# Dilated prompt attention: one head per unit with scaling on GpSimd, or two heads per unit with scaling on VectorE

**Profiler page.** One profiled execution on the slowest core, in us unless ns is written; L12 is line 12 of the kernel. 1 busy time (PEld: TensorE's weight loads), 2 busy tenths in 40 slices (PEclk: granted clock), 3 DMA queues, 4 the chain that ended last, 5 costly groups with the idle time before them and its releaser, 6 DMA issues. The chain is left out here.

```text
span 3651.9 us, 48433 instructions
## 1 busy us (share of the span) xinstructions
PE 3029.6 (83%) x20203; PEld 2740.1 (75%) x20203; DVE 1379.9 (38%) x2706; ACT 892.0 (24%) x1572; POOL 992.3 (27%) x457
## 2 busy tenths in 40 slices
PE   6665785977678899977978878889988788889998
PEld 6542675944468899977867767789966688879998
DVE  6663410078432422242644463321045211242224
ACT  4210220044112411132321231222122110342212
POOL 2220120034103533333322122233234000353331
PEclk9766897589669999988987788799988766999999
DMA  4102225341012222222200120013210320222221
GB/s 144 38 0 69 59 65 85 93 193 53 29 29 75 64 81 81 82 69 77 72 14 24 37 60 25 14 58 97 68 42 1 115 87 29 90 68 83 81 81 61
DMA packets 219654, 237.10 MB, mean 65 GB/s; under 512 B 40972, under 2 KB 186700, under 8 KB 218830
## 3 DMA queue, kind: packets, MB, share of 16 engines
q1 hardware_dynamic: 204734, 229.39, 20.4%
q10 hardware_dynamic: 14704, 4.63, 0.6%
HBM read 212.06 MB, written 48.35 MB: 71 GB/s over the span
## 5 line engine op out<-in xcount | busy, mean ns | idle before, releaser
L270 POOL TENSOR_TENSOR WRr<-WR,WH 128x2048 fp32r<-128x2048 f32 (+3 forms) x98 | 442.6, 4516 | 957.5 <-ACT WH L258 957.5
L2020 PE MATMUL PS<-HH,WRr 128*128 128x288 f32 x1152 | 343.1, 298 | 0.0
L410 PE MATMUL PS<-HH,WH 128*128 128x288 f32 (+1 forms) x928 | 278.7, 300 | 52.0 <-PEq L96 52.0
L410 PE MATMUL PS<-YTr,WRr 128*128 128x288 f32 x1024 | 304.6, 297 | 0.0
L410 PE MATMUL PS<-YTr,lt_WX 128*128 128x288 f32 x1408 | 281.8, 295 | 0.0
L410 PE MATMUL PS<-HTr,WH 128*128 128x288 f32 (+1 forms) x928 | 278.0, 300 | 0.0
L410 PE MATMUL PS<-HH,WRr 128*128 128x288 f32 (+1 forms) x928 | 278.0, 300 | 0.0
L258 ACT CAST WH<-WR 128x2048 fp32r<-128x2048 f32 (+3 forms) x98 | 180.4, 1842 | 386.9 <-DMA WR<-in_mlp_w 192.8
L2020 PE MATMUL PS<-HH,WH 128*128 128x288 f32 x768 | 228.6, 298 | 9.5 <-POOL HTr L2008 8.7
L410 PE MATMUL PS<-WH,HH 128*128 128x256 f32 (+3 forms) x760 | 219.6, 289 | 18.8 <-PEq L96 18.8
L410 PEld LDWEIGHTS PS<-YTr,lt_WX 128*128 128x128 f32 x1408 | 227.1, 188 | 0.1
(11 more groups left out here) (631 smaller groups left out, 6889.6 us busy)
## 6 DMA issues: line engine op xcount, KB each, us to landing
WR<-in_mlp_w SPq DMA_DIRECT2D x64, 1024.0 KB, 5.6
WR<-in_cd_w_in SPq DMA_DIRECT2D x34, 1024.0 KB, 5.4
out_dil_s<-in_cache_dil_kv SPq DMA_DIRECT2D x2, 7936.0 KB
WR<-in_ab_w_in SPq DMA_DIRECT2D x10, 1024.0 KB, 5.3
HT<-in_cache_dil_kv SPq DMA_DIRECT2D x16, 512.0 KB, 5.0
d_V<-in_cache_dil_kv SPq DMA_DIRECT2D x16, 512.0 KB, 5.0
past_rows<-in_cache_nsa_kv SPq DMA_DIRECT2D x16, 256.0 KB, 3.4
YT<-in_state_ssm ACTq DMA_DIRECT2D x16, 256.0 KB, 4.6
```

The source lines that it names most:

```text
L270: pool.tensor_tensor(K.WRr[:, n % RING, 0:used], K.WR[:, n % RING, 0:used], high_slot(K, i, used).bitcast(F32), ALU.subtract).then_inc(K.l ...
L410: last = pe.matmul(out, a, b, start=(n == 0), stop=(n == 3 * len(terms) - 1))
L2020: last = pe.matmul(out, a[:, k, c], h[:, k, x], start=(n == 0), stop=(n == 3 * KT - 1))
```

**Old kernel.**

- median of 3 executions: 3657.1 us (3653.39 to 3663.52)
- profiled execution, its own time: 3654.23 us
- its span: 3651.9 us
- busy over the span: TensorE 83%, VectorE 38%, ScalarE 24%, GpSimd 27%
- stretch 2655 to 2850 us (the stage of the change), busy: TensorE 160.3, VectorE 97.9, ScalarE 50.4, GpSimd 78.3 us
- granted TensorE clock in that stretch: 0.82

**Computes.**

```python
for gi, (win, dstep) in enumerate(DIL_PATTERNS):
    qg, kg, vg = dil[:, :, 0, gi], dil[:, :, 1, gi], dil[:, :, 2, gi]
    ...
    if is_prompt:
        o_g, lse_g = dilated_prompt(qg, kg, vg, win, dstep)
    ...
    outs.append(o_g)
    lses.append(lse_g)
wts = jax.nn.softmax(jnp.stack(lses), axis=0)
o_dil = jnp.sum(wts[..., None] * jnp.stack(outs).astype(jnp.float32), axis=0)
```

**Patch.** A unit becomes a pair of heads and a query tile (16 units). The two heads' scores lie in six banks, on the two row halves of the array, issued one after the other; their values go to the two column halves, into one bank. Each head keeps a softmax chain of its own. The scaling moves from GpSimd to VectorE. The transposes go through one bank in turns of two key blocks for both heads, and ScalarE makes all copies out of it, into four slots. Buffers for probabilities go from three to two.

```diff
@@ -2962,7 +2962,7 @@
                     DilatedMasks(nc, c2))
         KD = sb("d_K", [P, DG * HP, TOK])
         V = sb("d_V", [P, TT, DG * DW])
-        spare = sb("d_spare", [P, 1280])
+        spare = sb("d_spare", [P, 2048])
         KST = spare[:, 0:2 * DW].rearrange("p (s n) -> p s n", s=2)
         dilated_keys(nc, K, chunk + 2 * DG, KD, KST)
 
@@ -3056,14 +3056,16 @@
 
 def dilated_prompt_heads(nc, K, q_tiles, KD, V, spare):
 
-    units = [(h, i) for h in range(DH) for i in range(NT)]
+
+    HP = DH // 2
+    units = [(hp, i) for hp in range(HP) for i in range(NT)]
     N = len(units)
     work = K.HT[:].rearrange("p k n -> p (k n)")
-    SE = (work[:, 0:1280], work[:, 1280:2560], spare)
-    PT = work[:, 2560:5120].rearrange("p (s n) -> p s n", s=2)
+    SE = [work[:, 2560 * r:2560 * (r + 1)].rearrange("p (e n) -> p e n", e=2) for r in range(2)]
+    PT = spare[:, 0:2048].rearrange("p (s e n c) -> p s e n c", s=4, e=2, n=2)
     with ExitStack() as ctx:
-        nm = ctx.enter_context(nc.sbuf_tensor("f_nm", [P, 3], F32))
-        sm = ctx.enter_context(nc.sbuf_tensor("f_sm", [P, 3], F32))
+        nm = ctx.enter_context(nc.sbuf_tensor("f_nm", [P, 3, 2], F32))
+        sm = ctx.enter_context(nc.sbuf_tensor("f_sm", [P, 3, 2], F32))
 
         def pieces(i):
 
@@ -3077,9 +3079,11 @@
 
             return [(g, k) for g, _, a, b in pieces(i) for k in range(a // P, b // P)]
 
-        with stage(nc, "s_mm", "s_read", "nm_ready", "exp_done", "r_ready", "p_ready", "turned", "t_act", "t_dve",
-                   "pv_done", "y_out", "v_out", "dve_link") as (block, s_mm, s_read, nm_ready, exp_done, r_ready, p_ready,
-                                                               turned, t_act, t_dve, pv_done, y_out, v_out, dve_link):
+        turns = [(u, keys(i)[c:c + 2], c) for u, (_, i) in enumerate(units) for c in range(0, len(keys(i)), 2)]
+        first_turn = [next(t for t, (v, _, _) in enumerate(turns) if v == u) for u in range(N)] + [len(turns)]
+
+        with stage(nc, "s_mm", "s_read", "nm_ready", "exp_done", "p_ready", "turned", "t_out", "pv_done", "y_out",
+                   "dve_link") as (block, s_mm, s_read, nm_ready, exp_done, p_ready, turned, t_out, pv_done, y_out, dve_link):
             @block.sync
             def _(sp):
 
@@ -3098,122 +3102,110 @@
             @block.tensor
             def _(pe):
                 def scores(u):
-                    h, i = units[u]
-                    r = slice((h % 2) * HD, (h % 2 + 1) * HD)
-                    if u:
-                        pe.wait_ge(s_read, u)
+                    hp, i = units[u]
                     for g, _, a, b in pieces(i):
-                        last = pe.matmul(K.PS[:, g, 0:b - a], q_tiles[4 * g + h // 2][r, i * P:(i + 1) * P],
-                                         KD[r, 4 * g + h // 2, a:b], start=True, stop=True)
-                    last.then_inc(s_mm, 1)
-
-                def turn(u):
-                    n = len(keys(units[u][1]))
-                    pe.wait_ge(p_ready, u + 1)
-                    if u:
-                        pe.wait_ge(t_act, u)
-                        pe.wait_ge(t_dve, u)
-                    for k in range(n):
-                        last = pe.transpose(K.PSF[:, 1536 + k * P:1536 + (k + 1) * P], SE[u % 3][:, k * P:(k + 1) * P], K.ident[:])
+                        if u and g == 0:
+                            pe.wait_ge(s_read, 2 * u)
+                        for e in range(2):
+                            r = slice(e * HD, (e + 1) * HD)
+                            last = pe.matmul(K.PS[:, 2 * g + e, 0:b - a], q_tiles[4 * g + hp][r, i * P:(i + 1) * P],
+                                             KD[r, 4 * g + hp, a:b], start=True, stop=True)
+                        last.then_inc(s_mm, 1)
+
+                def turn(t):
+                    u, ks, c = turns[t]
+                    if c == 0:
+                        pe.wait_ge(p_ready, 2 * (u + 1))
+                    if t:
+                        pe.wait_ge(t_out, t)
+                    for e in range(2):
+                        for n in range(len(ks)):
+                            o = (2 * e + n) * P
+                            last = pe.transpose(K.PS[:, 6, o:o + P], SE[u % 2][:, e, (c + n) * P:(c + n + 1) * P], K.ident[:])
                     last.then_inc(turned, 1)
 
-                def values(u):
-                    h, i = units[u]
-                    out = K.PS[(h % 2) * HD:(h % 2 + 1) * HD, 6 + h % 2, i * P:(i + 1) * P]
-                    if i == 0 and h >= 2:
-                        pe.wait_ge(y_out, h - 1)
-                    pe.wait_ge(t_act, u + 1)
-                    pe.wait_ge(t_dve, u + 1)
-                    ks = keys(i)
+                def values(t):
+                    u, ks, c = turns[t]
+                    hp, i = units[u]
+                    if i == 0 and c == 0 and hp:
+                        pe.wait_ge(y_out, hp)
+                    pe.wait_ge(t_out, t + 1)
                     for n, (g, k) in enumerate(ks):
-                        last = pe.matmul(out, V[:, k, g * DW + h * HD:g * DW + (h + 1) * HD], PT[:, u % 2, n * P:(n + 1) * P],
-                                         start=(n == 0), stop=(n == len(ks) - 1))
+                        for e in range(2):
+                            v = g * DW + (2 * hp + e) * HD
+                            last = pe.matmul(K.PS[e * HD:(e + 1) * HD, 7, i * P:(i + 1) * P], V[:, k, v:v + HD],
+                                             PT[:, t % 4, e, n, :], start=(c + n == 0), stop=(c + n == len(keys(i)) - 1),
+                                             skip_group_check=True)
                     last.then_inc(pv_done, 1)
 
-                for s in range(N + 3):
+                for s in range(N + 1):
                     if s < N:
                         scores(s)
-                    if 2 <= s < N + 2:
-                        turn(s - 2)
-                    if s >= 3:
-                        values(s - 3)
+                    if s >= 1:
+                        for t in range(first_turn[s - 1], first_turn[s]):
+                            turn(t)
+                            if t:
+                                values(t - 1)
+                values(len(turns) - 1)
 
             @block.scalar
             def _(act):
-                def evacuate(u):
-                    n = len(keys(units[u][1]))
-                    m = min(n, 4) * P
-                    act.wait_ge(turned, u + 1)
-                    if u >= 2:
-                        act.wait_ge(pv_done, u - 1)
-                    act.copy(PT[:, u % 2, 0:m], K.PSF[:, 1536:1536 + m]).then_inc(t_act, 1)
-
-                for u in range(N):
-                    if u >= 3:
-                        evacuate(u - 3)
-                    n = len(keys(units[u][1])) * P
-                    act.wait_ge(nm_ready, u + 1)
-                    act.activation(SE[u % 3][:, 0:n], SE[u % 3][:, 0:n], ACT.Exp, scale=SCALE, bias=nm[:, u % 3:u % 3 + 1],
-                                   accum_out=sm[:, u % 3:u % 3 + 1]).then_inc(exp_done, 1)
-                for u in range(N - 3, N):
-                    evacuate(u)
-
-            @block.gpsimd
-            def _(pool):
-                for u in range(N):
-                    n = len(keys(units[u][1])) * P
-                    pool.wait_ge(r_ready, u + 1)
-                    pool.tensor_scalar(SE[u % 3][:, 0:n], SE[u % 3][:, 0:n], sm[:, u % 3:u % 3 + 1], None,
-                                       ALU.mult).then_inc(p_ready, 1)
+                for s in range(N + 1):
+                    if s < N:
+                        n = len(keys(units[s][1])) * P
+                        for e in range(2):
+                            act.wait_ge(nm_ready, 2 * s + e + 1)
+                            act.activation(SE[s % 2][:, e, 0:n], SE[s % 2][:, e, 0:n], ACT.Exp, scale=SCALE, bias=nm[:, s % 3, e:e + 1],
+                                           accum_out=sm[:, s % 3, e:e + 1]).then_inc(exp_done, 1)
+                    if s >= 1:
+                        for t in range(first_turn[s - 1], first_turn[s]):
+                            m = len(turns[t][1])
+                            act.wait_ge(turned, t + 1)
+                            if t >= 4:
+                                act.wait_ge(pv_done, t - 3)
+                            act.copy(PT[:, t % 4, :, 0:m, :], K.PS[:, 6, :].rearrange("p (e n c) -> p e n c", e=2, n=2)[:, :, 0:m, :])\
+                               .then_inc(t_out, 1)
 
             @block.vector
             def _(dve):
                 do = Chain(dve, dve_link)
 
-                def front(u):
-                    h, i = units[u]
-                    dve.wait_ge(s_mm, u + 1)
-                    if u >= 3:
-                        dve.wait_ge(turned, u - 2)
+                def front(u, e):
+                    i = units[u][1]
+                    if u >= 2:
+                        dve.wait_ge(turned, first_turn[u - 1])
```

(59 more changed lines are left out.)

**Effect.** The edit cost 0.53% of the run time.

The changed kernel takes 3676.2 us (median of five, 3675.4 to 3685.8) against 3657.1: ratio 1.0053, 95% interval [1.0035, 1.0071]. It is slower by 19 us, less than half of the 43 us that were forecast.

The account below looks back on a forecast made before the run. One loop through TensorE, VectorE and ScalarE bounds the dilated stage: 48 to 58 us per pair of heads, taken as about 55 against 44.0, so four pairs lose some 43 us. Forecast 3700 us, range 3670 to 3735.

Parts of the forecast that it names:

- the 43 us that were forecast: Dilated attention's prompt part: about 55 us per pair of heads against 44.0, so four pairs lose some 43 us.
- The loop, summed over a step: Last tile of a pair: scores, fronts, scaling, exponential and turns add to 17 to 21 us; a pair has 2.7 times its columns.
- A scaling of 1280 columns: VectorE's scaling of the second head of the previous unit, between two fronts: 1.5 us, bounded by the reduce of the same width.
- 5.2 and 9.4 us for five turns: Last tile's turns through one bank, each 0.58 us copy alternating with transposes: about 5.2 us at high clock, 9.4 at low.
- 1 to 2: Fixed costs of the small tiles, which took a pair of heads from 46 to 57 us to 48 to 58.
- a high-clock and a low-clock case: TensorE's five turns in the last tile: about 5.2 us at the high clock, 9.4 at the low one.
- The pace before: Dilated attention before the change: exponentials of two equal units start 22.0 us apart, so two heads take 44.0 us.
- Filling and draining: Ends of the dilated stage: the prediction had no term for them, only four pairs losing some 43 us.
- a real gain on TensorE: Paired half-array products: eight value records take 0.66 us, a 512-column pair of scores 1.13 us.
- The rival: Dilated stage: steps overlap and VectorE's about 27 us per pair of heads sets the pace, near 3590 us; faster had chance 0.09.

**Why the forecast had the direction right and the size wrong.**

The change makes the kernel slower because the steps of a unit now form one closed loop. Scores of the next unit stand in TensorE's program behind all turns of the previous one (a turn transposes two key blocks of both heads into the one bank), VectorE scales one head between its two fronts (mask additions and maximum of a head), and ScalarE's copies stand behind both exponentials. Before, TensorE worked on three units at different steps. With a third buffer and the scores issued one step earlier, and nothing else changed, the time fell from 3676.2 to 3598.8 us, and a pair of heads from 54.6 to 33.5 us. The third buffer without the earlier scores left 3675.4 us; the earlier scores without the third buffer were not tried. So it is the order, and it costs 77 us against the same work in an open order. TensorE's clock explains only a part of them: with the loop left closed and needless products put into TensorE's waits, which held the stage's granted clock at 0.96 (0.90 in the open loop), the kernel still took 3654.4 us, 56 us above the open loop.

**The loop, summed over a step.** The forecast added scores, first front, scaling, second front, exponential and turns of the widest query tile, scaled the sum by columns and expected about 55 us for a pair of heads. Measured: 54.6. The loop is there as described, but that its pace came out so close is partly luck. A scaling of 1280 columns took 0.89 us where it had 1.5. A round (a turn, its copy and the values of the turn before) took 1.33 us at the high clock and 2.10 at the low one, where its 5.2 and 9.4 us for five turns come to 1.04 and 1.88; the value products, which it left out of the turns, take half of a low round, 1.05 us. The step with the widest fronts took 17.0 us and held the four turns of the unit before, not five. With a fifth it would take 18.3 to 19.1 us, an estimate from the two rounds, and 2.7 times that is 50 to 52; so 3 to 5 us of a pair do not shrink with the columns, where the forecast had 1 to 2.

**The clock.** The forecast put turns between a high-clock and a low-clock case. Measured: 26 of the 52 full turns (four transposes each) ran wholly at the low level. The granted clock of the stage fell from 0.83 to 0.73, with waits of 1.3 to 4.0 us on TensorE in every step. With the needless products in those waits it was 0.96, and the kernel took 3654.4 us. So 22 us hang on the clock, a little more than the whole measured loss of 19. The Trainium skill, TensorE: Matmul & The Clock Gate, What's actually happening, says that the array is throttled to 1.2 GHz by default and that activity releases it to 2.4 GHz. The trace agrees in the main: in the changed kernel transposes start 213 ns apart behind a wait of 3.95 us and 109 ns apart four microseconds later. The clock does not fall behind every wait: a turn behind 3.37 us of idle time still ran at the high level.

**The pace before: the step that failed first.** The forecast took the 22.0 us between two exponentials of the kernel before as the time of every head, 44.0 for two. Over six heads the mean is 23.3, so 46.6 us for two: the single interval lay for the most part in the fastest pair of heads, 44.90 us at a granted clock of 0.89, while the pairs on either side took 46.34 us at 0.86 and 48.49 us at 0.82. The loss per pair is 54.6 - 46.6 = 8.0 us and not 11, which takes some 12 us off over four pairs.

**Filling and draining: the step that was left out.** The forecast multiplied the loss of a pair by four and stopped. But the two pipelines do not fill and empty alike. The stage before is 195.8 us, four pairs at 46.6 are 186.3: 9.5 us more. The changed stage is 216.5 us, four pairs at 54.6 are 218.3: 1.8 us less. These are remainders; the ends of the stages show where they lie (timelines of TensorE, before and after):

```profile
2840.84 1.97 PE L3117 MATMUL PS<-ident,HT 128*128 128x128 f32 x8 [4.65 <-POOL HT L3166]
...
2846.85 4.14 PE L3129 MATMUL PS<-HT,d_V 128*64 128x128 f32 x36
```
```profile
2874.13 0.66 PE L3124 MATMUL PS<-ident,HT 128*128 128x128 f32 x4
...
2875.46 0.66 PE L3124 MATMUL PS<-ident,HT 128*128 128x128 f32 x4
```

Before, 13.2 us pass from the seventh head's copy (2839.38) to the end of the stage, with a wait of 4.65 us for GpSimd and the last transposes and values behind each other. After, the last turns follow each other every 1.33 us, with no scores, front or exponential of another unit between them. The difference gives back 11.3 us. Together: 4 x 8.0 - 11.3 = 20.7 us, the growth of the stage, beside 19 us of the whole kernel; the forecast had 43. Either of these two steps alone accounts for some 11 or 12 us of the difference.

**The gains.** The forecast called the paired half-array products a real gain on TensorE. It is, and so is the move of the scaling: the scaling of 1280 columns takes 0.89 us on VectorE where GpSimd took 3.52, and eight value records go in 0.59 us where one half alone would need eight times 109 ns, an estimate of 0.87 us. TensorE's busy time in the stage fell from 160.8 to 130.1 us. But in the closed loop TensorE only waited longer, and its clock fell from 0.83 to 0.73. With the loop opened the same products and scaling took 3598.8 us, 58 us less than the kernel before. How much of the 77 us is owed to GpSimd's part and how much to the paired products was not tried.

**The other way the time could have ended.** The rival said that steps overlap and VectorE's 27 us for a pair of heads set the pace, near 3590 us. That is not what the changed kernel does, but it is near what it does with the loop opened: 3598.8 us, at 33.5 us for a pair, of which VectorE is busy 25.5.

**What to carry to other kernels.**

When units are merged and buffers go from three to two, write each engine's program for two successive steps side by side and look for a cycle that passes through all of them; if there is one, the pace is the sum along it, whatever the engines' busy times say. Compare stages as pace times units plus fill and drain, and take the pace from several units: a shallower pipeline loses pace and wins back some of its ends. Look at TensorE's granted clock too: here it waited some microseconds in every step, and that cost another 22 us.

**What the runs showed of the hardware that was not expected.**

Products that go to different column halves of the array ran at the same time also where the program had them two by two, head by head, and not alternating: starts in pairs 13 ns apart, eight records in 0.59 us, and the same 3676.2 us. Doing needless work on TensorE in its waits (418 records) raised the stage's granted clock from 0.73 to 0.96 and made the kernel 22 us faster.
